# Down weights loaded with two neighbouring rows on a partition, inner values turned from every second column

## The diff under test

The load puts rows 2p and 2p + 1 of a piece of 256 rows on partition p, where it put rows p and 128 + p. Each partition then takes 8 KB that lie together in memory, where it took two pieces of 4 KB. So that the inner index on the partitions agrees with that, transpose c reads every second column of a stretch of 256 columns, beginning at c mod 2.

```diff
             def load_dn(e, g, place=None, landed=None):
...
-                sp_.dma_start(dn_pair[g] if place is None else place, src.rearrange("(f p) d -> p f d", p=P)).then_inc(dn_in[g] if landed is None else landed, 16)
+                sp_.dma_start(dn_pair[g] if place is None else place, src.rearrange("(p f) d -> p f d", p=P)).then_inc(dn_in[g] if landed is None else landed, 16)
...
+            def turn_hid():
+
+                for c in range(KD):
+                    chunk = hid[:, (c // 2) * 2 * P + c % 2:(c // 2 + 1) * 2 * P:2]
+                    mm = pe.transpose(banks[6 + c // 4][:, (c % 4) * SLOTS:(c % 4 + 1) * SLOTS], chunk, ident[0:SLOTS, 0:SLOTS])
+                mm.then_inc(hid_turned, 1)
...
                     if g == 4:
                         pe.wait_ge(idx_copied, it + 3)
                         pe.wait_ge(hid_ready, it + 1)
-                        turn(hid, hid_turned)
+                        turn_hid()
...
             pe.wait_ge(hid_ready, trip + 1)
-            turn(hid, hid_turned)
+            turn_hid()
```

## The computation

```python
def expert_block(args):
    xb, e = args
    hid = clamped_swiglu(xb @ w_gu[e] + b_gu[e])   # inner width 1024
    return hid @ w_down[e] + b_down[e]             # w_down[e]: 1024 x 1024
```

## Where the time went without the edit

| what | value |
|---|---|
| median of three runs | 1550.62 us (1549.6 to 1553.49) |
| the profiled execution: its time, its span | 1549.3 us, 1547.6 us |
| PE (TensorE) busy | 1475.5 us, 95% |
| PEld (TensorE weight loads) busy | 1016.1 us, 66% |
| DVE (VectorE) busy | 1228.2 us, 79% |
| ACT (ScalarE) busy | 996.3 us, 64% |
| chain that ended last | PE 80% |
| loads of down weights | 128 of 1024 KB, median 7.1 us from issue to landing |
| DMA packets | 92873 |

### One profiled run, no edit

How to read it: one execution, slowest core, us unless ns; L and a number is a source line. 1 busy time by engine, 2 the same in 40 slices (tenths; PEclk the granted TensorE clock), 3 DMA queues, 4 the chain that set the end, 5 groups by cost and what they waited for, 6 DMA issues and landing times.

```text
span 1547.6 us, 21067 instructions
## 1 busy us (share of the span) xinstructions
PE 1475.5 (95%) x6887; PEld 1016.1 (66%) x6887; DVE 1228.2 (79%) x1136; ACT 996.3 (64%) x796; POOL 378.9 (24%) x309
## 2 busy tenths in 40 slices
PE   5989989996999999999999999999999999999995
PEld 5866654454666666666766766666666766666662
DVE  4233454336899999999999999999999999999995
ACT  4234333232677777777777777777777777777773
POOL 3002222001222222223332222222223333222221
PEclk9999999996999999999999999999999999999997
DMA  8301002517899999999999999999999999999954
GB/s 297 105 6 46 10 1 108 198 48 279 312 371 367 376 375 361 373 375 371 367 352 377 361 387 369 372 376 364 367 372 363 377 368 367 360 387 362 388 195 143
DMA packets 92873, 454.73 MB, mean 294 GB/s; under 512 B 11358, under 2 KB 11728, under 8 KB 60080
## 3 DMA queue, kind: packets, MB, share of 16 engines
q1 hardware_dynamic: 84320, 432.37, 73.0%
q0 software_dynamic: 8528, 22.04, 6.4%
HBM read 438.93 MB, written 20.12 MB: 297 GB/s over the span
## 4 chain that ended last, share of the span: by engine, by line
PE 80%; DVE 2%; ACT 1%; DMA 1%; issue 0%; POOL 0%; POOLq 0%; ACTq 0%; DVEq 0%
PE bank L709 70%; PE bank L672 4%; PE bank L703 3%; PE bank L724 1%; PE bank L564 1%; PE bank L661 0%; DMA sum_rows<-misc,row_idx 0%; PE bank L697 0%; PE bank L651 0%; DVE ring L1431 0%; PE bank L621 0%; DVE res L1425 0%; DMA ring<-sum_rows 0%; ACT ring L1002 0%; DVE parts L1348 0%
## 5 line engine op out<-in xcount | busy, mean ns | idle before, releaser
L709 PE MATMUL bank<-parts 128*96 128x512 f32 x3072 | 993.1, 398 | 2.2 <-ACT misc L954 2.2
L1200 DVE TENSOR_TENSOR low<-ring,parts 128x2048 fp32r<-128x2048 f32 x384 | 870.4, 2288 | 73.7 <-ACT parts L908 73.7
L908 ACT ACTIVATE parts<-ring 128x2048 fp32r<-128x2048 f32 x384 | 738.7, 1924 | 276.1 <-PE bank L709 276.0
L709 PEld LDWEIGHTS bank<-parts 128*96 128x96 f32 x3072 | 498.7, 162 | 223.5 <-issue 15.8
L709 PE MATMUL bank<-low,parts 128*96 128x512 f32 x1536 | 608.7, 396 | 0.0
L709 PEld LDWEIGHTS bank<-low,parts 128*96 128x96 f32 x1536 | 249.2, 162 | 99.1
L1534 POOL DMA_INDIRECT misc<-ffn_rows,tok_idx x32 | 79.8, 2493 | 644.3 <-DVE tok_idx L1290 644.3
L553 PE MATMUL bank<-parts 128*128 128x512 f32 (+4 forms) x888 | 152.3, 331 | 6.6 <-DVE misc L1091 3.2
L553 PEld LDWEIGHTS bank<-parts 128*128 128x128 f32 (+1 forms) x888 | 129.8, 192 | 32.0 <-DVE parts L1046 9.5
L1557 POOL DMA_INDIRECT gate_rows_sb<-gate_rows,gate_idx x32 | 88.0, 2750 | 25.0 <-POOL gate_idx L1554 25.0
L1046 DVE TENSOR_TENSOR parts<-ring,parts 128x512 fp32r<-128x512 f32 x40 | 28.4, 709 | 67.6 <-ACT parts L812 67.6
(11 more groups left out here) (208 smaller groups left out, 874.9 us busy)
## 6 DMA issues: line engine op xcount, KB each, us to landing
ring<-in_w_gu_dram SPq DMA_DIRECT2D x256, 1024.0 KB, 7.4
ring<-in_w_down_dram SPq DMA_DIRECT2D x128, 1024.0 KB, 7.1
ring<-in_w_in_dram SPq DMA_DIRECT2D x6, 2048.0 KB, 9.2
ring<-in_w_out_dram SPq DMA_DIRECT2D x1, 4096.0 KB, 12.8
res<-in_x_dram SPq DMA_DIRECT2D x4, 512.0 KB, 5.2
sum_rows<-misc SPq DMA_DIRECT2D x4, 512.0 KB, 12.4
ffn_rows<-ring SPq DMA_DIRECT2D x4, 512.0 KB, 3.9
ring<-sum_rows SPq DMA_DIRECT2D x4, 512.0 KB, 4.9
```

What stands on the lines that cost most here:

```text
L709: mm = pe.matmul(out_bank[0:SLOTS, :], lhs[:, x_half, k, :], w[:, q * 512:(q + 1) * 512], start=(start and n == 0), stop=(stop and n == 2))
L908: act.activation(stage[:, g % STAGES, :, :], src, ACT.Copy).then_inc(hi_done, step_of(it, g))
L1200: v.tensor_tensor(dst, src, stage[:, g % STAGES, :, :].bitcast(F32), ALU.subtract).then_inc(lo_done, step_of(it, g))
```

## Forecast, written ahead of the run

The prediction took TensorE to bound the loop over the experts; loads at 0 us and spaced transposes at 0 us summed to 0 us on 1550.62. With a small gain left for the first items, it predicted 1550.3 us, range 1546 to 1556.

## Timing with the edit

Run time went up by 0.53%.

The changed kernel took 1560.05 us (median of 7 runs, 1556.49 to 1561.45), beside 1549.6 us for the kernel before in its 7 runs (1548.89 to 1553.59). The two medians lie 10.45 us apart. The ratio, which is not simply that of the two medians, is 1.0053, with a 95% interval of 1.0039 to 1.0067: slower by 0.53%, about 8.2 us, and by that interval between 6.0 and 10.4 us. The profiled execution took 1558.81 us, with a span of 1557.0 us.

A forecast was written before the change was run, and what follows sets the result against it.

The forecast's parts named there:

- TensorE sets the time in the loop: In the loop over the experts, the chain between 800 and 880 us holds nothing but PE, without waiting.
- cheaper loads would bring nothing: The 128 loads of down weights, in pieces twice as long, land earlier but nobody was waiting for them: 0 us.
- The small gain that was left open for the first items: For the first items, loads might delay the gathers of rows, leaving a small gain; no separate size given.
- a step of 8 bytes is read as fast as one of 4: In 32 turns of the inner values, 256 of the 520 transposes, reading every second column adds 0 us.
- The way to a slower time: Spaced weight load lies bare between transposes; if one's time doubled, 256 x 0.083 = 21 us, ending at 1572 us.
- A chance of 0.10: For the whole kernel, the predicted chance of it being slower by over 0.3%.
- the weight load overlaps its neighbours: In the transposes on PE, a weight load lasts 142 ns but overlaps its neighbours, at 0.083 us per transpose.

## Review

### Why the prediction was wrong

The forecast was 1550.3 us, with nothing added by either half of the change; the kernel took 1560.05 us. The main cause of the longer time is the transposes' spaced weight load. Reading every second column, a load of 96 x 128 float32 took 217 ns instead of 142, a turn of eight took 0.92 us instead of 0.66 on a chain that is PE without a gap, and 32 turns make 32 x 0.26 = 8.3 us. The measured ratio of 1.0053 is 8.2 us, and its interval (1.0039 to 1.0067) is 6.0 to 10.4 us, so it leaves room for a further 2 us either way; in the profiled executions the stretch with 31 of the turns grew by 8.04 us. With the spaced turn alone and the old loads the kernel was slower as well (ratio 1.0079, 1.0058 to 1.0100), and its turn took the same 0.92 us. With the 8 KB loads and the old turn it was level (0.9998, 0.9982 to 1.0013). With the 8 KB loads, and VectorE reading every second column in the product that makes the inner values, so that the turn found neighbours, it was level too (0.9998, 0.9980 to 1.0015), and the turn took 0.66 us.

- That TensorE sets the time in the loop: right. In the changed kernel the chain there is PE alone, and PE was busy for all 400 us between 800 and 1200 us. This is also why the 0.26 us of each turn came out in the time in full: 8.04 us over 31 turns.
- That cheaper loads would bring nothing: right, within 0.2%. 16384 packets fewer made a ratio of 0.9998 (0.9982 to 1.0013) with the 8 KB pieces alone. ScalarE's copies, the first readers of the weights, wait for PE (282.9 us over the changed kernel) and not for a transfer, so the loads had slack. The small gain that was left open for the first items did not show either.
- That a step of 8 bytes is read as fast as one of 4: wrong, and this is the step that failed. It was an expectation with no row behind it: among the rows there was no weight load that steps over columns. The term was set at 0 us and measured 256 transposes x 0.0325 us = 8.3 us. The way to a slower time was named, with a transpose twice as long and 21 us, and it is the way things went, at a smaller size: the measured transpose is longer by 39% (0.115 beside 0.083 us). A chance of 0.10 was too small for a price that could only be guessed and that would lie on the chain in full.
- That the weight load overlaps its neighbours: half right. The load grew by 75 ns and the transpose on the chain by 33, so 42 ns of it did not reach the chain and 33 did. Why just so much did is a reading of rows and not a test: products follow each other every 0.233 us with a weight load of 162 ns, which fits between two of them, while transposes follow each other every 0.083 us, less than even the old load of 142 ns. No run put a spaced load between products.
- What the forecast did not take up is whether the price depends on how far the step goes. Between two and four columns it does not: with every fourth column turned, and the down weights loaded as before, the weight load took 219 ns, the turn 0.92 us, and the ratio was 1.0060 (1.0039 to 1.0082).

In the Trainium skill, "SBUF — State Buffer", under "Door 1: The DMA port swizzle", a note says that accesses keep the full bandwidth as long as at least two fall in the same 16-byte line, and that each new line has a penalty. By that rule every second float32 would be free, with two of them in a line, and every fourth, with one in a line, would pay. For TensorE's weight load the trace disagrees on the first: 142 ns for neighbours and 217 ns for every second. Every fourth does pay, 219 ns, but no more than every second. The same note also puts the free stride at 4 float32; by that reading every fourth would be free too, and it was not. For VectorE's two-operand product the free step of 8 bytes agrees: 1222 ns with and without it. The measurement decides for the weight load.

### What to carry to other kernels

An operand's order in memory is part of its price on the engine that sets the time. When a layout has to be permuted, let the engine that has slack try the step, and measure it there: the same permutation cost 8.3 us as a spaced weight load of TensorE, and nothing as a spaced read of VectorE, whose instruction stayed at 1222 ns. Before a change to loads is counted as a gain, look at what the first reader of the loaded tile waits for; here it was PE for all but 0.1 us of the idle time before the copies, so fewer and longer pieces were worth 0 us. A term whose price no row shows, on a gapless chain, deserves a real share of the chances and not a zero.

### What the runs showed of the hardware that was not expected

- A float32 weight load of 96 x 128 for a transpose took 142 ns from neighbouring columns, and 217 and 219 ns from every second and every fourth. The price is the same for both steps, as far as these two sizes show. Why it is so was not tried.
- The price stands without traffic of DMA: the last turn of the changed kernel, between 1516.33 and 1517.27 us, took 0.94 us, while the DMA share in the 2.8 us from its start was 0.00. The last turn of the kernel before took 0.68 us, at a DMA share of 0.00 as well.
- Halving the number of packets for 134 MB of weights (128 loads of 1 MB, 32768 packets of 4 KB to 16384 of 8 KB) left the rate at 367 beside 369 GB/s between 800 and 1200 us, where PE set the pace.
- The instruction with which SyncE issues a down load of 1 MB took 333 ns in the median with pieces of 8 KB and 373 ns with pieces of 4 KB. It did so in all three kernels of each kind.
